# State and outputs of the recurrent branch one pipeline step later, and four branch gates computed in the last two steps

**Trace summary.** The page is one execution under the profiler, slowest core; times in us unless marked ns, Lnnn a source line. Parts: engine busy times, 40 slices in busy tenths (PEclk is TensorE's granted clock), DMA queues, the critical chain, the costliest instruction groups (busy, mean ns, idle before and its releaser), DMA issues.

```text
span 4361.5 us, 55005 instructions; the slowest of 8 cores (4343.5 to 4361.5 us)
## 1 busy us (share of the span) xinstructions
PE 3943.3 (90%) x21168; PEld 1934.4 (44%) x21168; DVE 2418.6 (55%) x3033; ACT 1845.3 (42%) x2365; POOL 583.4 (13%) x846
## 2 busy tenths in 40 slices
PE   4999999887869899999979999998887698999999
PEld 2444444454544444444434444444555444444444
DVE  4555541276664547898444555314667545379962
ACT  4332331466662215555323332315666613165541
POOL 0000001134322000111000000011243310001100
PEclk9999999988879999999989999999898899999999
DMA  5212115522108335554332211272221263265542
GB/s 132 36 20 28 25 21 88 64 25 35 28 20 139 60 41 174 59 58 75 107 65 37 33 24 23 33 102 34 35 25 25 68 109 47 37 185 56 57 85 102
DMA packets 385696, 263.57 MB, mean 60 GB/s; under 512 B 277152, under 2 KB 334880, under 8 KB 385184
## 3 DMA queue, kind: packets, MB, share of 16 engines
q0 software_dynamic: 339360, 125.33, 26.0%
q1 hardware_dynamic: 46080, 134.72, 9.5%
HBM read 327.64 MB, written 57.67 MB: 88 GB/s over the span
## 4 chain that ended last, share of the span: by engine, by line
PE 75%; DVE 9%; ACT 8%; issue 5%; DMA 2%; POOL 1%; ACTq 0%; DVEq 0%; SPq 0%; POOLq 0%
PE pt L1666 14%; PE pt L1682 7%; PE pt L534 5%; PE pt L455 5%; PE pt L579 5%; PE pt L853 4%; PE pt L461 3%; PE pt L867 3%; PE pt L1405 3%; PE pt L1408 3%; PE pt L574 3%; PE pt L553 3%; PE pt L1343 3%; PE pt L1016 2%; PE pt L1005 2%
## 5 line engine op out<-in xcount | busy, mean ns | idle before, releaser
L1666 PE MATMUL pt<-xnT,u_w 128*128 128x512 bf16 x2816 | 610.9, 380 | 3.4 <-ACT xnT L1577 3.4
L853 PE MATMUL pt<-xnT,h_w 128*128 128x512 bf16 x2048 | 469.6, 385 | 0.0
L1666 PEld LDWEIGHTS pt<-xnT,u_w 128*128 128x128 bf16 x2816 | 275.9, 98 | 336.9 <-issue 7.0
L1705 ACT ACTIVATE u_hc<-pt,prm 128x512 f32<-128x512 f32 x352 | 273.4, 779 | 252.2 <-PE pt L1666 252.1
L811 POOL TENSOR_SCALAR h_R<-h_T,h_mh 128x128 bf16<-128x128 f32 x480 | 279.9, 596 | 333.0 <-DVE h_T L1216 327.6
L853 PEld LDWEIGHTS pt<-xnT,h_w 128*128 128x128 bf16 x2048 | 199.9, 100 | 231.7 <-issue 14.2
L1682 PE MATMUL pt<-u_wdn,u_actT 128*128 128x512 bf16 x1344 | 295.3, 379 | 0.0
L455 PE MATMUL pt<-r_wv,xnT 128*128 128x512 bf16 x1024 | 237.5, 389 | 38.6 <-DMA r_wv<-w_in 16.1
L1722 DVE SCALAR_TENSOR_TENSOR u_hc<-pt,prm,u_hc 128x1023 f32<-128x1023 f32 (+1 forms) x176 | 225.8, 1283 | 53.1 <-ACT u_hc L1705 39.5
L534 PE MATMUL pt<-xnT,r_wg 128*128 128x512 bf16 x1024 | 227.5, 379 | 9.7 <-ACT r_V L593 9.7
L579 PE MATMUL pt<-r_roT,r_wro 128*128 128x512 bf16 x1024 | 231.5, 379 | 0.0
(11 more groups left out here) (257 smaller groups left out, 6975.5 us busy)
## 6 DMA issues: line engine op xcount, KB each, us to landing
u_w<-w_up POOLq DMA_DIRECT2D x88, 256.0 KB, 5.0
mret<-r_stg SPq DMA_DIRECT2D x64, 256.0 KB, 3.0
h_w<-w_in POOLq DMA_DIRECT2D x64, 256.0 KB, 6.5
h_mr<-mret SPq DMA_DIRECT2D x64, 256.0 KB, 5.7
xs<-o_yb SPq DMA_DIRECT2D x32, 512.0 KB, 3.5
d_xb<-xs SPq DMA_DIRECT2D x32, 512.0 KB, 3.9
u_wdn<-w_down POOLq DMA_DIRECT2D x44, 256.0 KB, 5.9
r_wv<-w_in POOLq DMA_DIRECT2D x8, 1024.0 KB, 12.1
```

Of the source, the lines that this page charges most:

```text
L853: r = e.matmul(ps[b + j], lhsT=h_w.tile(w)[:, k, :], rhs=xnT[:, k, g * 512:(g + 1) * 512], start=k == 0, stop=k == 7)
L1666: r = e.matmul(ps[i * 4 + g], lhsT=w[:, k, :], rhs=xnT[:, k, g * 512:(g + 1) * 512], start=k == 0, stop=k == 7)
L1705: e.activation(out=hc[i][:, g * 512:(g + 1) * 512], in_=ps[i * 4 + g], func=AF.Identity, scale=cw, bias=cb)._wait_ge(*pe.after("up", l, f, ...
```

**Old kernel.**

- median of 3 runs: 4366.73 us
- the profiled execution: 4363.07 us
- its span, slowest core: 4361.5 us (cores 4343.5 to 4361.5)
- mean granted TensorE clock: 0.960 to 0.962 on all cores
- TensorE busy: 3943.3 us, 90%
- VectorE busy: 2418.6 us, 55%
- ScalarE busy: 1845.3 us, 42%
- GpSimd busy: 583.4 us, 13%

**Task.**

```python
# per layer, xn = rms_norm(x); u = xn @ w_in[l]
(rq, rk, rv, rg, hq, hz_f, hz_b, hi, hg, fu, ga) = jnp.split(u, split_points, axis=-1)
lf_f, k_f = hgrn2_gate(hz_f, lower_bounds[0, l])     # log f, 1 - f
lf_b, k_b = hgrn2_gate(hz_b, lower_bounds[1, l])
ho_f = hgrn2_scan(hqh, k_f, lf_f, hih)               # S_t = f_t S_{t-1} + k_t (x) v_t, o_t = S_t^T q_t
ho_b = flip(hgrn2_scan(flip(hqh), flip(k_b), flip(lf_b), flip(hih)))
ho = _rms(ho_f + ho_b) * hgrn_norm_w[l]
ho = ho.reshape(B, S, HGRN_V_W) * jax.nn.silu(hg)
y_hgrn = ho @ w_hgrn_o[l]
g_ret, g_hgrn, g_fft = jnp.split(jax.nn.sigmoid(ga), 3, axis=-1)
mix = (g_ret * y_ret + g_hgrn * y_hgrn + g_fft * y_fft) @ w_out[l]
```

**Patch.** The state of a head is run one step later (step 2h+4 for 2h+3), and its outputs too (2h+5 for 2h+4); there are 20 steps for 19. In output steps without values, q stands where the first value unit would and gt where q stood. The branch gates of four column blocks (0, 1, 2 and 4, for 0 and 1) are made as projection units in steps 18 and 19, in the places of zf, zb, q and gt; two of them take their weights from an early load into the merge's ring. The merge makes the other four gates itself and adds those four blocks last.

```diff
-    NSTEP = 19
+    NSTEP = 20
-    MERGE = (2, 3, 4, 5, 6, 7, 0, 1)
+    MERGE = (3, 5, 6, 7, 0, 1, 2, 4)
+    FIRST = (0, 1, 2, 4)
 # hgrn_pool
+            if i == 18:
+                e.wait_ge(*dve.after("hk", l, 15))
+                for n in range(2):
+                    e.dma_start(out=h_mw.tile(14 * l + n), in_=wcols(dwin[l], C_GA + 1024 + FIRST[2 + n] * 128, 128)).then_inc(*h_mw.load())
-            if i >= 3 and i % 2 == 1:
-                h = (i - 3) // 2
+            if i >= 4 and i % 2 == 0:
+                h = (i - 4) // 2
...
 # hgrn_pe
         def project(kind, i):
+            last = i + 2 * (kind == "gt") - 18
+            if last >= 0:
+                branch_gate(2 * last + (kind in ("q", "gt")), int(kind in ("zb", "gt")))
+                return
...
         for i in range(NSTEP):
-            if i >= 17:
-                branch_gate(i - 17, 0)
-                branch_gate(i - 17, 1)
-            if i % 2 == 1:
-                h = (i - 3) // 2
+            if i % 2 == 0:
+                h = (i - 4) // 2
                 project("zf", i)
                 project("zb", i)
...
             else:
-                h = (i - 4) // 2
+                h = (i - 5) // 2
                 c = h >= 0
+                v = i % 4 == 1
                 project("zf", i)
                 if c:
                     scores(h, 0)
                 project("zb", i)
                 if c:
                     outputs(h, 0)
                     scores(h, 1)
-                values(i, 0)
+                if v:
+                    values(i, 0)
+                else:
+                    project("q", i)
                 if c:
                     outputs(h, 1)
                     scores(h, 2)
-                project("q", i)
+                if v:
+                    project("q", i)
+                else:
+                    project("gt", i - 2)
                 if c:
                     outputs(h, 2)
                     scores(h, 3)
-                values(i, 1)
+                if v:
+                    values(i, 1)
                 if c:
                     outputs(h, 3)
-                project("gt", i - 2)
+                if v:
+                    project("gt", i - 2)
...
         for p in range(1, 8):
             for g in range(NG):
-                if p < 6:
+                if p < 4:
                     merge_gate(p, g)
                 merge_out(p, g)
```

More of the change, by code:

```diff
@@ L717, in h_units @@
             u += [("gt", i - 2)] if 2 <= i < 18 else []
-            u += [("mg", i - 16, k) for k in range(2)] if i == 16 else []
-        return u + [("mg", 1, k) for k in range(2)]
+            u += [("mg", 2 * (i - 18) + n, k) for n in range(2) for k in range(2)] if i >= 18 else []
+        return u
     hunits = h_units()
@@ L811, in hgrn_pool @@
                         e.tensor_scalar(out=h_R[:, d, m, :], in0=h_T[:, d, (m - 1) % 8, :], scalar1=half, scalar2=half, op0=ALU.mult, op1=ALU.mult)._wait_ge(*dve.after("T", l, h, m, d)).then_inc(*pool.step("R", l, h, m, d))
-        e.wait_ge(*dve.after("hk", l, 15))
         for p in range(8):
             c = MERGE[p]
-            for i in (0, 1) if p < 6 else (1,):
-                if p >= 2:
-                    e.wait_ge(*pe.after("hga", l, p - 2, 3))
+            for i in (0, 1) if p < 4 else (1,):
+                if p == 1:
+                    e.wait_ge(*pe.after("mg", l, 3, 1))
+                elif p >= 2:
+                    e.wait_ge(*pe.after("hga", l, (0, 1, 2, 2, 3, 3)[p - 2], 3))
                 if i == 0:
@@ L821, in hgrn_pool @@
                     src = dwho[l].rearrange("(h p) n -> p h n", p=128)[:, :, c * 128:(c + 1) * 128]
-                e.dma_start(out=h_mw.tile(14 * l + (2 * p + i if p < 6 else 6 + p)), in_=src).then_inc(*h_mw.load())
+                e.dma_start(out=h_mw.tile(14 * l + (2 + 2 * p + i if p < 4 else 6 + p)), in_=src).then_inc(*h_mw.load())
             if p >= 2:
@@ L936, in squares, with branch_gate @@
             r.then_inc(*pe.step("hss", l, h, k))
-        def branch_gate(c, k):
-            b = unit(("mg", c, k))
-            if c == 0 and k == 0:
+        def branch_gate(n, k):
+            b = unit(("mg", n, k))
+            if n == 0 and k == 0:
                 e.wait_ge(*hwv_in.landed(5 * l + 4))
+            elif n >= 2 and k == 0:
+                e.wait_ge(*h_mw.landed(14 * l + n - 2))
             for j in range(2):
@@ L944, in branch_gate @@
                 for kk in range(8):
-                    r = e.matmul(ps[b + j], lhsT=h_wv[:, kk, c * 128:(c + 1) * 128], rhs=xnT[:, kk, g * 512:(g + 1) * 512], start=kk == 0, stop=kk == 7)
-            r.then_inc(*pe.step("mg", l, c, k))
+                    w = h_wv[:, kk, n * 128:(n + 1) * 128] if n < 2 else h_mw.tile(14 * l + n - 2)[:, kk, :]
+                    r = e.matmul(ps[b + j], lhsT=w, rhs=xnT[:, kk, g * 512:(g + 1) * 512], start=kk == 0, stop=kk == 7)
+            r.then_inc(*pe.step("mg", l, n, k))
         for i in range(NSTEP):
-            if i >= 17:
-                branch_gate(i - 17, 0)
-                branch_gate(i - 17, 1)
-            if i % 2 == 1:
-                h = (i - 3) // 2
+            if i % 2 == 0:
+                h = (i - 4) // 2
                 project("zf", i)
@@ L1000, in merge_gate @@
             elif g == 2:
-                e.wait_ge(*act.after("hsg0", l, 1, 1))
+                e.wait_ge(*act.after("hsg0", l, 3, 1))
             if g == 0:
-                e.wait_ge(*h_mw.landed(14 * l + 2 * p))
+                e.wait_ge(*h_mw.landed(14 * l + 2 + 2 * p))
             for k in range(8):
-                r = e.matmul(ps[b], lhsT=h_mw.tile(14 * l + 2 * p)[:, k, :], rhs=xnT[:, k, g * 512:(g + 1) * 512], start=k == 0, stop=k == 7)
+                r = e.matmul(ps[b], lhsT=h_mw.tile(14 * l + 2 + 2 * p)[:, k, :], rhs=xnT[:, k, g * 512:(g + 1) * 512], start=k == 0, stop=k == 7)
             r.then_inc(*pe.step("hgb", l, p, g))
@@ L1009, in merge_out @@
             b = (4, 6, 0, 2)[g]
-            mw = 14 * l + (2 * p + 1 if p < 6 else 6 + p)
-            if p >= 6:
+            mw = 14 * l + (3 + 2 * p if p < 4 else 6 + p)
+            if p >= 4:
                 e.wait_ge(*dve.after("hy_", l, p - 1, g))
@@ L1102, in exponents, with branch_gate @@
                     e.activation(out=h_L[:, d * 1025:d * 1025 + 1024], in_=h_SG[i % 2][:, d, :], func=AF.Ln, scale=hp[:, 1, d, i // 2:i // 2 + 1], bias=hp[:, 0, d, i // 2:i // 2 + 1])._wait_ge(*act.after("sig", l, i, ("zf", "zb")[d])).then_inc(*act.step("hln", l, i, d))
-        def branch_gate(c, k):
-            e.activation(out=first_gate(c, k), in_=hpair(("mg", c, k)), func=AF.Sigmoid)._wait_ge(*pe.after("mg", l, c, k)).then_inc(*act.step("hsg0", l, c, k))
+        def branch_gate(i, n, k):
+            n += 2 * (i - 18)
+            if n >= 0:
+                e.activation(out=first_gate(FIRST[n], k), in_=hpair(("mg", n, k)), func=AF.Sigmoid)._wait_ge(*pe.after("mg", l, n, k)).then_inc(*act.step("hsg0", l, n, k))
         for i in range(NSTEP):
[L1108 to L1112, removed]
+            if i % 2 == 0:
+                h = (i - 4) // 2
                 if i < 16:
                     sigmoids(i)
+                branch_gate(i, 0, 0)
+                branch_gate(i, 0, 1)
                 if h >= 0:
@@ L1121, in hgrn_act @@
                     queries(i)
+                branch_gate(i, 1, 0)
                 values(i, 1)
@@ L1124, in hgrn_act @@
                     gates(i - 2)
+                branch_gate(i, 1, 1)
                 exponents(i, None)
             else:
-                h = (i - 4) // 2
+                h = (i - 5) // 2
                 c = h >= 0
@@ L1133, in hgrn_act @@
                 values(i, 0)
+                if i < 16 and i % 4 == 3:
+                    queries(i)
+                branch_gate(i, 1, 0)
                 if c:
                     square(h, 1)
-                if i < 16:
+                if i < 16 and i % 4 == 1:
                     queries(i)
+                if 2 <= i < 18 and i % 4 == 3:
+                    gates(i - 2)
+                branch_gate(i, 1, 1)
                 if c:
@@ L1142, in hgrn_act @@
                     square(h, 3)
-                if 2 <= i < 18:
+                if 2 <= i < 18 and i % 4 == 1:
                     gates(i - 2)
                 exponents(i, h if c else None)
-        for p in range(6):
+        for p in range(4):
             for g in range(NG):
@@ L1299, in hgrn_dve @@
                 else:
-                    e.wait_ge(*act.after("hsg0", l, c, 1))
+                    e.wait_ge(*act.after("hsg0", l, 3, 1))
                     gate = merged[:, c, gs]
```

**After the run.** Run time went up by 1.3%.

The changed kernel takes 4425.8 us (median of 4 runs, lowest 4421.34), the one before 4367.07 us (4 runs beside it): ratio 1.0132, 95% interval 1.0109 to 1.0155. The range of the forecast was missed, on the slow side. They compare with runs of the kernel before made beside them, which took 4365.87 to 4367.42 us here and 4380.11 to 4425.64 us beside the experiments. The profiled execution took 4428.19 us.

A forecast was written before the change was run, and what follows sets the result against it. The prediction took a loop through TensorE, ScalarE's Exp and VectorE's decayed q and k to pace the recurrent stage. Credits of 5, 12 and 9 us made 26 us a layer, 52 over two: 4315 us, range 4275 to 4350.

The forecast's parts named there:

- VectorE's own work keeps a state step: Recurrent stage, state run a step later: the state step stays near 24.8 us because of VectorE's own work.
- the transposes' wait for k would turn into a wait for ScalarE's sigmoid: TensorE, recurrent stage: most of 36.9 us becomes a wait for a bank pair the sigmoid empties; 5 us a layer credited.
- gt and q in new places shorten the output steps without values: Output steps without values: 3.6 us leaves the path to Exp, q fills part of a wait; 12 us a layer credited.
- the added step and the shorter output step of the seventh head cancel: Recurrent stage: added step costs about 17 us, head 6's output step becomes about as much shorter than 33.3; net zero.
- the last steps could take two more gates at little cost: Merge: two of six gates, 15.8 of 47.3 us, move into last steps with idle TensorE time; 9 us credited.
- The way named as the strongest to a slower time: Last head: eight gate units stretch the drain, added step uncovered; about +14 us a layer, 4395 us; slower by over 2% 0.03.

**Why the prediction was wrong.**

The forecast was 4315 us, faster by 52 us; the time is 4425.8 us, slower by 59.

**The main cause, and the step that failed: GpSimd's program order, which had no term in the sum.** The forecast said that VectorE's own work keeps a state step (one in which VectorE runs the states of a head) near 24.8 us. It measured 33.2 us, because VectorE did not only work in it: it stopped for GpSimd. GpSimd makes the decayed states, scaled copies of VectorE's states that the outputs need, and a slot of VectorE's ring of 8 states is free only when GpSimd has read it. Moving the states to the even steps put the decayed states behind that step's weight loads in GpSimd's order, of which the last waits for the next step's first projection; VectorE stopped for 37.6 us in the first layer and 37.9 in the second. With the decayed states put ahead of the loads and nothing else changed, the same step took 24.9 us (k ends at 1019.16 and 1044.07) and the kernel 4346.69 us in its profiled execution, against 4428.19 with the change as made; by ratio it took 0.9932 of the time before. With such a wait put ahead of the decayed states in the old kernel, that kernel became slower by 1.62%. So the wait is both enough to make the loss and needed for it.

The Trainium skill, "PSUM — Partial Sum Buffer", section "Engine vs sequencer instructions", states that the queues of ScalarE, VectorE and GpSimdE are strict FIFO. The trace agrees: 30 operations whose first input was ready at 1040.3 began at 1049.5, after a load that had been waiting 32.97 us. The diff showed the line that moved; what was missed was to read whose waits stand before it on its engine. GpSimd was busy 13% of the span, and that share said nothing of it.

**That the transposes' wait for k would turn into a wait for ScalarE's sigmoid: right; the 5 us a layer credited for it are not seen.** In the first layer TensorE's wait before the transposes went from 42.3 to 2.9 us and its waits for the sigmoid from 7.9 to 49.2 us; with GpSimd's order mended they are 2.9 and 46.9 us. From the first head's states to the seventh's, that mended kernel, which has q and gt in their new places too, takes 358.5 us for 370.4 before. The new places of q and gt alone, in the old kernel, give 353.2 to 362.9 us by core, and as large a gain in all (35 us, against 30 for the mended change). So moving the states back freed a wait that wasn't the limit; no run moved them alone, and what that is worth by itself stays open.

**That gt and q in new places shorten the output steps without values: right.** The forecast took 3.6 us off the wait for Exp and credited 12 us a layer. With only these places changed in the old kernel, VectorE's wait for Exp fell by 3.9 us in the step read (6.45 to 2.56), that step from 33.2 to 27.7 us, and the kernel by 35 us, about 17 a layer with an interval of 9 to 26.

**That the added step and the shorter output step of the seventh head cancel: wrong in size.** The first state came 24.5 us later, where 17 were reckoned, 24.8 less a state run of 7.5. The added step is one of those that fill the pipeline, and leaving the state run out of it saved nothing: by the ends of k it takes 23.4 us without a state run (873.36 to 896.81), and in the old kernel the same step took 23.3 us with one (872.67 to 896.01). ScalarE's Exp paces it. Where the state run was, VectorE now waits 9.0 us for Exp, as the line of its decayed q shows, after and before:

```profile
889.97 2.29 DVE L1239 SCALAR_TENSOR_TENSOR h_q<-h_q,h_E 128x2048 bf16<-128x2048 f32 x1 [9.00 <-ACT h_E L1095]
```

```profile
889.06 2.36 DVE L1209 SCALAR_TENSOR_TENSOR h_q<-h_q,h_E 128x2048 bf16<-128x2048 f32 x1 [0.20 <-ACT h_E L1076]
```

The gap between the last two states, which holds the shortened output step, fell by 10.4 us, where about 17 were reckoned. Net 14.1 us a layer were lost.

**That the last steps could take two more gates at little cost: right.** The merge fell from 99.5 to 87.1 us on the slowest core (96 to 99 and 80 to 87 over the eight), and the end of the last head came 33.0 for 28.6 us after its states, since gate units stand ahead of its scores. Of the 12.4 us 8.0 remain; 9 were credited.

**The way named as the strongest to a slower time** was a stretched drain (the last head's scores and outputs behind the gate units) with the added step uncovered, priced together at about 14 us a layer. The added step was uncovered, at the 14.1 us above; the drain stretched by 4.4 us, less than the merge saved. Neither made the change a loss: with GpSimd's order mended both stay (12.7 and 4.4 us), and the kernel is faster than before.

The sum of the first layer: 24.5 + 28.3 - 5.8 - 10.4 + 4.4 - 12.4 = 28.6 us (first state, first five heads, sixth, seventh, drain, merge), twice that is the 59 us but for 2. The 28.3 us of the first five heads turn into 6.4 us gained (300.7 for 307.1) when GpSimd's order is mended.

**What to carry to other kernels.**

When work moves to another step of a pipeline, list for every engine what now stands before it in that engine's program order and what that waits for; an engine that is 13% busy held the loop here while it waited for a buffer that a later step frees. Put transfers for later steps behind the computation that others wait for, and check a ring's reader as well as its writer. A wait that is taken away on an engine that doesn't pace the loop comes back as the next wait.

**What the runs showed of the hardware that was not expected.**

The granted TensorE clock fell behind waits of 4 to 8 us, and the slow stretch went where the wait went. By windows, first the kernel before: the granted clock (the third value from the end) of the projections ahead of the transposes, of the transposes after a 5.4 us wait, and of the next projection:

```profile
1228.00:1236.00 8.00, 8.00 (x38) 3.43 (x36) 2.29 (x1) 7.65 (x10) 0.00 (x0) 1.00 0.27 36
1241.40:1245.00 3.60, 3.55 (x33) 3.55 (x34) 3.60 (x4) 3.57 (x5) 0.00 (x0) 0.50 0.21 80
1245.00:1249.00 4.00, 4.00 (x22) 1.79 (x20) 3.62 (x6) 3.98 (x5) 0.00 (x0) 0.90 0.16 64
```

and after: the transposes without a wait, the projection after 4.36 us of waiting for the sigmoid, and the one that follows the scores, which had waited 8.13 us:

```profile
1026.30:1028.20 1.90, 1.90 (x33) 1.76 (x31) 0.86 (x1) 1.77 (x3) 0.00 (x0) 1.00 0.00 0
1032.60:1038.60 6.00, 6.00 (x16) 2.16 (x17) 5.42 (x9) 5.61 (x6) 0.00 (x0) 0.56 0.22 89
1056.90:1062.90 6.00, 6.00 (x19) 2.08 (x16) 3.75 (x3) 4.54 (x5) 6.00 (x7) 0.59 0.01 3
```

At 0.50, the lower of the two levels (1.2 GHz), 32 transposes took 3.57 us; at 1.00 (2.4 GHz) 1.95. The projections of 16 matmuls behind the new waits ran mostly at the lower level (0.56 and 0.59 on the mean) and took 6.2 and 6.0 us, where one at 1.00 takes 3.6 (the one at 1044.40). So the change moved the slow clock from short work to longer work: 1.6 us saved on the transposes and 0.5 on the projection behind them (4.12 us before), 2.6 and 2.4 us lost on two projections of this head. Over the first layer TensorE's busy time for these projections rose from 234.5 to 253.1 us and that for the transposes fell from 28.6 to 17.2. This isn't the main cause of the loss: where GpSimd's order was mended, these projections still took 246.1 us and the sigmoid waits were still there, yet the kernel was faster than before.
